# A gated hybrid decoder step: the pooling branch's window sums and the sum of both branches move from GpSimd to VectorE

**Trace summary.** The page is one execution under the profiler, slowest core; times in us unless marked ns, Lnnn a source line. Parts: engine busy times, 40 slices in busy tenths (PEclk is TensorE's granted clock), DMA queues, the critical chain, the costliest instruction groups (busy, mean ns, idle before and its releaser), DMA issues.

```text
span 1372.6 us, 21266 instructions
## 1 busy us (share of the span) xinstructions
PE 1359.2 (99%) x8272; PEld 1345.0 (98%) x8272; DVE 934.4 (68%) x1642; ACT 686.5 (50%) x992; POOL 197.3 (14%) x200
## 2 busy tenths in 40 slices
PE   9999999999999999999999999999999999999997
PEld 7999999999999999999999999999999999999997
DVE  7999655668985456789744567887445589964443
ACT  7565444355664444566633445665333556653332
POOL 2003021110031211001212110012220200130001
PEclk9999999999999999999999999999999999999999
DMA  6544533247535333464363335653532366534337
GB/s 211 143 127 124 207 124 118 98 129 208 134 109 210 120 123 108 130 193 137 108 222 109 122 108 147 177 149 124 191 122 96 137 174 201 178 108 173 117 99 95
DMA packets 140259, 195.91 MB, mean 143 GB/s; under 512 B 83712, under 2 KB 100480, under 8 KB 138496
## 3 DMA queue, kind: packets, MB, share of 16 engines
q1 hardware_dynamic: 140160, 194.56, 46.4%
HBM read 174.91 MB, written 19.61 MB: 142 GB/s over the span
## 4 chain that ended last, share of the span: by engine, by line
PE 90%; DVE 6%; DMA 1%; issue 1%; ACT 1%; SPq 1%; DVEq 0%; ACTq 0%
PE Z L519 28%; PE Z L521 28%; PE Z L520 28%; DVE wlo L1031 1%; DMA wraw<-w_all 1%; PE B L668 1%; PE B L658 1%; PE B L575 1%; DVE xres L1430 1%; PE B L552 0%; DVE snew L1191 0%; DMA ktm<-k_blocks 0%; DVE h_b L1071 0%; PE B L519 0%; PE B L521 0%
## 5 line engine op out<-in xcount | busy, mean ns | idle before, releaser
L1031 DVE TENSOR_TENSOR wlo<-wraw,whi 128x1024 fp32r<-128x1024 f32 x280 | 366.8, 1310 | 299.5 <-ACT whi L796 299.3
L519 PE MATMUL Z<-hhi,whi 128*128 128x416 f32 x1576 | 554.3, 352 | 0.0
L520 PE MATMUL Z<-hlo,whi 128*128 128x416 f32 x1576 | 549.4, 349 | 0.0
L521 PE MATMUL Z<-hhi,wlo 128*128 128x416 f32 x1576 | 549.4, 349 | 0.0
L796 ACT ACTIVATE whi<-wraw 128x1024 fp32r<-128x1024 f32 x280 | 295.6, 1057 | 442.2 <-PE Z L521 390.7
L519 PEld LDWEIGHTS Z<-hhi,whi 128*128 128x128 f32 x1576 | 295.9, 188 | 1.6 <-issue 0.6
L520 PEld LDWEIGHTS Z<-hlo,whi 128*128 128x128 f32 x1576 | 296.0, 188 | 0.5
L521 PEld LDWEIGHTS Z<-hhi,wlo 128*128 128x128 f32 x1576 | 295.8, 188 | 0.2
L521 PE MATMUL Z<-mhi,wlo 128*128 128x416 f32 x320 | 112.3, 351 | 0.0
L520 PE MATMUL Z<-mlo,whi 128*128 128x416 f32 x320 | 111.9, 350 | 0.0
L519 PE MATMUL Z<-mhi,whi 128*128 128x416 f32 x320 | 111.5, 348 | 0.0
(11 more groups left out here) (252 smaller groups left out, 1558.5 us busy)
## 6 DMA issues: line engine op xcount, KB each, us to landing
wraw<-w_all SPq DMA_DIRECT2D x280, 512.0 KB, 3.5
xres<-xT SPq DMA_DIRECT2D x5, 1664.0 KB, 7.1
xin<-xT SPq DMA_DIRECT2D x4, 1664.0 KB, 7.9
yT<-xres SPq DMA_DIRECT2D x4, 1664.0 KB, 8.8
v_blocks<-h_vt SPq DMA_DIRECT2D x80, 52.0 KB, 3.0
vtm<-v_blocks SPq DMA_DIRECT2D x20, 192.0 KB, 3.8
ktm<-k_blocks SPq DMA_DIRECT2D x20, 192.0 KB, 3.4
k_blocks<-kt SPq DMA_DIRECT2D x64, 52.0 KB, 1.9
```

What stands on the lines that cost most here:

```text
L519: pe.matmul(out, wh, xh, start=first, stop=False)
L520: pe.matmul(out, wh, xl, start=False, stop=False)
L521: return pe.matmul(out, wl, xh, start=False, stop=final)
L1031: dve.tensor_tensor(wlo[n % RING][:], raw(t, n)[:], whi[n % RING][:].bitcast(F32), ALU.subtract).then_inc(wlo_made, 1)
```

**Starting point.**

| | before |
|---|---|
| time, median of 3 runs | 1376.33 us (1374.49 to 1376.78) |
| profiled execution: its own time / its span | 1374.77 us / 1372.6 us |
| granted TensorE clock, mean | 0.998 |
| VectorE busy | 934.4 us (68%) |
| ScalarE busy | 686.5 us (50%) |
| GpSimd busy | 197.3 us (14%) |
| chain of waits that ended last | PE 90%, DVE 6% |

**Task.**

```python
h = rmsnorm(x, norm_g)
q, f, i, g_a, u, g_b, m_a, m_b = split(h @ w_in)
y_a = hgrn2(q, f, i, g_a) @ w_proj_a          # 4 heads, chunked recurrence
# pooling branch: 4 groups of 128 channels, windows 2, 4, 8, 16
pooled = trailing_mean(u, window[g]) - u       # sum of the last w rows, / w
mixed  = einsum('btgc,gcd->btgd', pooled, w_pool)
y_b = (mixed * pool_scale * silu(g_b)) @ w_proj_b
merged = sigmoid(m_a) * y_a + sigmoid(m_b) * y_b
out = x + merged @ w_out                       # then a final rmsnorm
```

**Patch.**

`windows` (all levels of a group's sums) is taken out of GpSimd's program, where it stood in slot 17 + 2g, and stands in VectorE's, in slot 18 + 2g, between the gate of b and `means`. The sum of `mA` and `mB` is issued by VectorE at the end of `merge`, in the same slot as before. Semaphores, buffers and shapes are the same. GpSimd keeps `x_sum` and `y_sum`.

```diff
@@ VectorE
+            def windows(t, last, g):
+                dve.wait_ge(z_sem("u", g), z_done(t, "u", g))
+                if g == 0 and last:
+                    dve.wait_ge(buf_landed, 16)
+                if g >= 1:
+                    dve.wait_ge(pooled_made, pooled_value(t, last, g - 1))
+                for level in range(g + 1):
+                    w = 1 << level
+                    n = PT if last else T
+                    if level:
+                        dve.wait_ge(win_made, win_value(t, last, g, level - 1, last))
+                    first = 2 * w - 1
+                    if level == 0:
+                        a = ext[:, g, first:BUF + n]
+                        b = ext[:, g, first - w:BUF + n - w]
+                    else:
+                        src = wins(level - 1)
+                        a, b = src(first, BUF + n), src(first - w, BUF + n - w)
+                    dve.tensor_tensor(wins(level)(first, BUF + n), a, b, ALU.add).then_inc(win_made, 1)
+                    if last:
+                        ...
+                        dve.tensor_tensor((pas, pbs)[level % 2][:, :, first:e], a, b, ALU.add).then_inc(win_made, 1)
@@ def merge(t, j):
                     dve.tensor_tensor(out[j % 2][:], z_bank(acc, j)[:, 0:T], gate[j % 3][:],
                                       ALU.mult).then_inc(z_sem(acc, j), 1)
+                dve.wait_ge(z_sem("ya", j), z_done(t, "ya", j))
+                dve.wait_ge(z_sem("yb", j), z_done(t, "yb", j))
+                dve.tensor_tensor(mA[j % 2][:], mA[j % 2][:], mB[j % 2][:], ALU.add).then_inc(merged, 1)
@@ VectorE, tile(t, last)
                         if s == 18 + 2 * g:
                             gated(t, "b", g, bg[g % 3], sb_made, cst[:, C_PS + g:C_PS + g + 1])
                         if s == 18 + 2 * g:
+                            windows(t, last, g)
                             means(t, last, g)
@@ GpSimd
-            def windows(t, last, g):
-            ...
@@ GpSimd, tile(t, last)
-                    for g in range(G):
-                        if s == 17 + 2 * g:
-                            windows(t, last, g)
                     kind, j = UNITS[s - 1] if s else (None, 0)
-                    if kind == "y":
-                        pool.wait_ge(z_sem("yb", j), z_done(t, "yb", j))
-                        pool.wait_ge(z_sem("ya", j), z_done(t, "ya", j))
-                        pool.tensor_tensor(mA[j % 2][:], mA[j % 2][:], mB[j % 2][:], ALU.add).then_inc(merged, 1)
```

More of the change, by code:

```diff
@@ L1201, in head_gate, with wins @@
                 dve.tensor_tensor(og[h % 2][:], og[h % 2][:], ga[h % 3][:], ALU.mult).then_inc(og_made, 1)
+            def wins(level):
+                return lambda lo, hi: (pa, pb)[level % 2][:, lo:hi]
+            def windows(t, last, g):
[18 more added lines that the diff above has]
+                    if last:
+                        e = BUF + NT
+                        if level == 0:
+                            a, b = exts[:, g, :, first:e], exts[:, g, :, first - w:e - w]
+                        else:
+                            ss = (pas, pbs)[(level - 1) % 2]
+                            a, b = ss[:, :, first:e], ss[:, :, first - w:e - w]
+                        dve.tensor_tensor((pas, pbs)[level % 2][:, :, first:e], a, b, ALU.add).then_inc(win_made, 1)
             def means(t, last, g):
@@ L1537, in y_sum @@
                 pool.tensor_tensor(yacc[:], yacc[:], ysq[j % 2][:], ALU.add).then_inc(yacc_made, 1)
-            def wins(level):
-                return lambda lo, hi: (pa, pb)[level % 2][:, lo:hi]
-            def windows(t, last, g):
[L1544 to L1571, removed]
             def tile(t, last):
```

**Outcome.** The kernel now needs 1.2% more time.

| | before | changed |
|---|---|---|
| time, median | 1376.21 us (4 runs, 1374.49 to 1376.78) | 1392.24 us (4 runs, 1391.15 to 1394.6) |
| ratio, 95% interval | | 1.0125 [1.0113, 1.0137] |
| profiled execution: its own time / its span | 1374.77 / 1372.6 us | 1391.15 / 1389.4 us |
| mean granted TensorE clock, profiled execution | 0.998 | 0.994 |
| the same in the other three runs | | 0.993, 0.994, 0.992 |

A forecast was written before the change was run, and what follows sets the result against it. The prediction took TensorE to set the time, its matmuls covering 1359.2 of 1372.6 us. Waits of 9.0 us in four tiles and 2.6 us in the last, together 11.6, on 1376.3 gave 1388 us, between 1384 and 1391.5.

The forecast's parts named there:

- Where it would bite: TensorE's mix of group 3, slack about 0.3 us; groups 0 to 2 have a unit or more of slack.
- The size of the wait: At group 3's mix: four sums cost 2.5 us, TensorE waits about 2.2 us; four tiles 9.0 us, last 2.6 us.
- TensorE could not regain it: After the wait of about 2.2 us at group 3's mix, TensorE has no slack in which to regain it.
- The sum of the gated branches costs nothing: Eight gated sums a tile move to VectorE, which idles much there; nothing was expected from it.
- The strongest way to the other side: VectorE reaches group 3 earlier, freed of GpSimd's interference; slack hides the four sums, time stays 1376 us; within 0.2%: chance 0.08.
- The step that failed: Final addition for the whole kernel: 1376.3 us before plus 11.6 us of waits at group 3's mixes is 1388 us.

**Why the prediction was right on the wait and wrong on the time.**

The main cause: VectorE makes the four dependent window sums of pooling group 3 between that group's gate and its means, where TensorE's mix had 0.3 us of slack. TensorE waits 2.3 us there in each of five tiles, 11.5 us in all, and after some of these waits its clock is halved for a while, which costs 4.5 to 6 us more (16.0 us less 11.5 for the change; 17.4 us with TensorE idle against 11.4 with it filled, for two versions on one chip). The time went from 1376.21 to 1392.24 us, a ratio of 1.0125 [1.0113, 1.0137].

- **Where it would bite** (only at the mix of group 3): right. With the sums of group 3 alone on VectorE the kernel took 1392.25 us; with them alone given back to GpSimd it took 1375.88 us, beside 1374.88 us before on that chip. In that last version three waits of 0.45 us stayed at this mix, from ScalarE and VectorE running later in the slots ahead; the prediction had no such path, and the time does not show it beyond its interval.
- **The size of the wait** (four sums of 0.63 us, 2.5 us, less 0.3 us of slack; 11.6 us in five tiles, 2.6 of them in the last): right in the sum, 11.5 us, with some luck in it. The waits were 2.38, 2.29, 2.29, 2.29 and 2.27 us. The last tile, for which 2.6 us stood, waited no more than the others, and these waited a little more than the 2.2 us; besides, four times 2.2 is 8.8 and not the 9.0 that was added.
- **TensorE could not regain it**: right. Its other waits were 4.7 us before and 4.6 us with the change, so there was nothing to make up the lost time from.
- **The sum of the gated branches costs nothing**: right. It stayed on VectorE in the version of 1375.88 us.
- **The strongest way to the other side** (VectorE gets to group 3 sooner and the slack hides the sums): did not happen, as the gate in the changed kernel still waited 0.55 us for ScalarE. It does happen if the sums are placed before that wait: 1373.75 us, ratio 0.9992 [0.9983, 1.0001].
- **The step that failed** was the last one, "1376.3 + 11.6 is 1388". It took TensorE as running on at full speed after each wait, so the loss of clock stood in the sum at nothing. In the profiled execution the granted clock stood at 0.50 for most of the 4 us behind three of the five waits and the matmuls started 0.35 us apart instead of 0.19: (1 - 0.57) x 4 = 1.7 us each, 5.2 us in sum. With TensorE given twelve products of no use to the result in the same wait, the clock stayed at 0.997 to 0.998 and the kernel took 1386.24 us, 11.4 us over before. The missing term was worth 4.5 to 6 us, and the range, with its upper end at 1391.5 us, left 3.6 us for it. Its size could not be read from the kernel before, whose TensorE waited 2.72 us once, at the start and with the clock at 1.00 behind it, and otherwise at most 0.8 us. But that kernel's own end shows that the clock can fall soon after TensorE stops. Its last matmul ends at 1364.05 us, and two windows of 1 us there read (us; PE, PEld, DVE, ACT, POOL busy; granted clock; DMA share; GB/s):

```profile
1364.00:1365.00 1.00, 0.05 (x1) 0.00 (x0) 0.00 (x0) 1.00 (x4) 0.00 (x0) 1.00 0.00 0
1366.00:1367.00 1.00, 0.00 (x0) 0.00 (x0) 1.00 (x3) 0.00 (x0) 0.00 (x0) 0.50 0.00 0
```

The clock was at 0.50 two microseconds after the last matmul, about as long as the wait that was forecast, and the range could have allowed for it. The Trainium skill, "TensorE: Matmul & The Clock Gate", section "Part 1: The HAM clock gate", says that full clock is kept only by activity and that the other level is half, 1.2 GHz against 2.4 GHz. By that rule the traces agree: 1.00 and 0.50 are the two levels seen here, and the fall comes behind an idle TensorE.

**What to carry to other kernels.**

Moving work to an engine with idle time is free or costly by where in its program it is put: find the wait that the work would stand behind, and the slack of what follows it; here the same operations one slot sooner took the ratio to the kernel before from 1.0125 to 0.9992, some 18 us. When a kernel has TensorE busy without a gap, price a new gap as its length and, besides, a possible stretch of half clock behind it, here 1.7 us behind seven of the ten gaps of 2.0 to 2.4 us in two traces. A wait repeated in every tile multiplies both.

**What the runs showed that was not expected.**

Half clock came behind gaps as short as 2.0 to 2.3 us, and not behind each of them: in the changed kernel's profiled execution three gaps of 2.29 us were followed by it, those of 2.38 and 2.27 us were not. In the version with group 3's sums alone on VectorE, the first four, of 2.32, 2.01, 2.00 and 2.01 us, were, and the last, of 2.26 us, was not. So the length alone doesn't decide it. The fall does not always come at the mix either: in the second tile of this version the matmul starts went from 0.19 to 0.35 us apart a few matmuls after it:

```profile
420.80 0.43 PE L519 MATMUL B<-pooled_hi,wph 128*128 128x416 f32 x1 [2.01 <-issue]
421.07 0.35 PE L520 MATMUL B<-pooled_lo,wph 128*128 128x416 f32 x1
...
421.45 0.41 PE L519 MATMUL Z<-hhi,whi 128*128 128x416 f32 x1
421.66 0.55 PE L520 MATMUL Z<-hlo,whi 128*128 128x416 f32 x1
422.01 0.55 PE L521 MATMUL Z<-hhi,wlo 128*128 128x416 f32 x1
```

What decides it for one gap stays open here. If the number of gaps that are hit varies from one execution to the next, that would fit the runs of the changed kernel (1391.15 to 1394.6 us, with the mean clock from 0.994 to 0.992); a trace of one execution of each kernel can't show it.

VectorE's own operations became shorter as GpSimd's work went. The weights' remainder (280 operations), kernel before:

```profile
L1031 DVE TENSOR_TENSOR wlo<-wraw,whi 128x1024 fp32r<-128x1024 f32 x280 | 366.8, 1310 | 299.5 <-ACT whi L796 299.3
```

and the changed kernel:

```profile
L1031 DVE TENSOR_TENSOR wlo<-wraw,whi 128x1024 fp32r<-128x1024 f32 x280 | 342.3, 1223 | 294.7 <-ACT whi L796 294.6
```

That is 24.5 us given back by this group, and 11.8 us more by the remainders of the means and of the branches' products; the two are most of the reason why 100 more operations, 56 us in sum, raised the busy time by 12.1 us only. The mean follows what GpSimd is left with: 1303 ns with group 3's sums alone moved, 1245 ns with them alone given back. In the latter kernel one of these operations took 2.11 us beside a window sum on GpSimd. The Trainium skill, "SBUF — State Buffer", section "SBUF: two separate sides", tells of a shared pair of ports that is held by one of the two at a time, a VectorE operation with two inputs in SBUF or a GpSimd operation that reads SBUF, while the other waits. The traces agree in direction, 1310 ns against 1223 ns. It did not show in the time: TensorE waited for a remainder of the weights for 0.2 us in both kernels.
